# A hybrid decoder step on eight cores: the input projection moved into the pooling mixer's slots, the pre-stage and the delta rule spread over the convolutional FFN stages

**Profiler page.** One profiled execution on the slowest core, in us unless ns is written; L12 is line 12 of the kernel. 1 busy time (PEld: TensorE's weight loads), 2 busy tenths in 40 slices (PEclk: granted clock), 3 DMA queues, 4 the chain that ended last, 5 costly groups with the idle time before them and its releaser, 6 DMA issues.

```text
span 2614.9 us, 46951 instructions; the slowest of 8 cores (2597.5 to 2614.9 us)
## 1 busy us (share of the span) xinstructions
PE 1973.7 (75%) x14876; PEld 1264.6 (48%) x14876; DVE 1563.7 (60%) x3062; ACT 1167.4 (45%) x2144; POOL 948.9 (36%) x1035
## 2 busy tenths in 40 slices
PE   6277656686788688879698888698879566889498
PEld 4245345474445355446355446365546333456265
DVE  5245553764764684765684765674856645465574
ACT  3244553462563462564463664363555243143152
POOL 4231244441254442244442243423234434422621
PEclk9567878797899799899799989799989787989599
DMA  8772779497588387478367444146344187945243
GB/s 152 141 129 84 143 149 189 91 181 192 127 197 174 80 179 220 129 193 200 80 171 212 135 155 155 59 135 188 106 139 147 57 167 152 302 144 168 62 125 114
DMA packets 190381, 387.05 MB, mean 148 GB/s; under 512 B 30794, under 2 KB 99546, under 8 KB 189657
## 3 DMA queue, kind: packets, MB, share of 16 engines
q1 hardware_dynamic: 147072, 288.00, 35.1%
q0 software_dynamic: 43072, 96.06, 24.7%
HBM read 421.64 MB, written 66.79 MB: 187 GB/s over the span
## 4 chain that ended last, share of the span: by engine, by line
PE 42%; DVE 16%; issue 13%; DMA 12%; POOL 8%; ACT 8%; SPq 1%; DVEq 0%; ACTq 0%; POOLq 0%
PE pb L1258 19%; PE pb L1359 9%; DVE arena L1003 7%; DMA w<-WS 3%; POOL arena L1436 3%; PE pb L1782 3%; DMA arena<-scr 3%; DVE U L834 2%; DMA WS<-wts 2%; PE pb L1267 2%; PE pb L1769 2%; ACT arena L1870 1%; PE pb L918 1%; POOL arena L2018 1%; DMA yp<-arena 1%
## 5 line engine op out<-in xcount | busy, mean ns | idle before, releaser
L1003 DVE SCALAR_TENSOR_TENSOR arena<-pb,vecs_sb,arena 128x384 f32<-128x384 f32 (+2 forms) x1488 | 800.5, 570 | 357.3 <-ACT arena L1285 290.2
L1258 PE MATMUL pb<-U,WS 128*128 128x386 bf16 (+1 forms) x4224 | 783.8, 332 | 89.1 <-DVE arena L1003 61.5
L1258 PEld LDWEIGHTS pb<-U,WS 128*128 128x128 bf16 x4224 | 404.5, 101 | 342.6 <-issue 144.2
L1285 ACT ACTIVATE arena<-pb,vecs_sb 128x384 f32<-128x384 f32 (+1 forms) x528 | 344.0, 655 | 379.5 <-PE pb L1258 283.0
L1340 POOL TENSOR_TENSOR arena<-arena 128x384 bf16<-128x384 f32 (+1 forms) x264 | 253.9, 962 | 529.4 <-ACT arena L1300 329.4
L1870 ACT ACTIVATE arena<-pb 128x512 bf16<-128x512 f32 (+1 forms) x461 | 259.4, 580 | 295.7 <-PE pb L1782 231.1
L1359 PE MATMUL pb<-arena,WS 128*128 128x384 bf16 (+1 forms) x2112 | 362.1, 323 | 15.4 <-DVE arena L1003 12.3
L918 PE MATMUL pb<-U,WS 128*128 128x387 bf16 (+3 forms) x1536 | 283.4, 340 | 33.3 <-DVE U L834 13.6
L1359 PEld LDWEIGHTS pb<-arena,WS 128*128 128x128 bf16 x2112 | 205.0, 99 | 130.4 <-issue 22.6
L1954 DVE TENSOR_TENSOR arena<-pb,msk 128x512 bf16<-128x512 f32 (+1 forms) x238 | 155.7, 667 | 157.5 <-PE pb L1769 156.9
L1782 PE MATMUL pb<-arena 128*128 128x128 bf16 (+1 forms) x1472 | 152.0, 236 | 129.3 <-ACT arena L1870 94.7
(11 more groups left out here) (199 smaller groups left out, 2402.8 us busy)
## 6 DMA issues: line engine op xcount, KB each, us to landing
WS<-w SPq DMA_DIRECT2D x274, 512.0 KB, 4.3
WS<-wts POOLq DMA_DIRECT2D x116, 512.0 KB, 8.7
WS<-w SPq DMA_DIRECT2D x130, 352.0 KB, 3.7
w<-WS SPq DMA_DIRECT2D x49, 512.0 KB, 7.4
WS<-wts POOLq DMA_DIRECT2D x62, 352.0 KB, 8.0
arena<-scr SPq DMA_DIRECT2D x34, 512.0 KB, 8.1
w<-WS SPq DMA_DIRECT2D x32, 352.0 KB, 7.0
w<-wts POOLq DMA_DIRECT2D x16, 512.0 KB, 12.1
```

The lines of the kernel that those rows point to most:

```text
L1003: i = dve.e.scalar_tensor_tensor(out=out[:, off:off + m], in0=pb[:, off + tap:off + tap + m], scalar=w, in1=out[:, off:off + m], op0=ALU.m ...
L1258: ins = pe.e.matmul(pb[:, 0:n + 2], lhsT=w[:, ab, kc, :], rhs=xn[:, kc, 0:n + 2], start=(kc == 0), stop=(kc == 7))
L1285: act.e.activation(out=b["t0"][s % 6][:, 0:n], in_=self.ring.of(k, sg, "up", s)[:, 2:2 + n], func=AF.Identity, bias=self.vcol(fcb, fc), sc ...
```

**Starting point.**

- time, median of 3 runs: 2620.95 us (2616.14 to 2621.75)
- the profiled execution: 2616.46 us, span 2614.9 us on its slowest core
- spans of the 8 cores: 2597.5 to 2614.9 us
- TensorE busy: 1973.7 us (75%)
- VectorE / ScalarE / GpSimd busy: 1563.7 (60%) / 1167.4 (45%) / 948.9 us (36%)
- granted TensorE clock, mean: 0.867
- DMA: 387.05 MB, mean 148 GB/s

**Reference program.**

```python
D_MODEL, BATCH, SEQ, DEC_BATCH, DEC_SEQ, N_META = 1024, 8, 2048, 128, 8, 16
GDN_HEADS, GDN_DK, GDN_DV, D_FF = 8, 128, 128, 2816

def gdn_mixer(h, conv_prev, S0, w_in, conv_w, A_log, dt_bias, norm_w, w_out, chunk):
    proj = jnp.einsum('bld,de->ble', h, w_in)             # 1024 -> 4096 + 16
    qkv_c, conv_new = causal_dwconv(conv_prev, qkv, conv_w)
    qkv_c = jax.nn.silu(qkv_c.astype(jnp.float32))
...
    o, S = gated_delta_rule(q, k, v, g, beta, S0, chunk)
    o = o * lax.rsqrt(jnp.mean(o * o, axis=-1, keepdims=True) + EPS) * norm_w.astype(jnp.float32)
    o = o * jax.nn.silu(z.astype(jnp.float32)).reshape(B, L, GDN_HEADS, GDN_DV)
    out = jnp.einsum('ble,ed->bld', o.reshape(B, L, GDN_VAL).astype(h.dtype), w_out)
...
def pool_mixer(h, prev, start_pos, w_grp, scale):
...
    for gi, win in enumerate(POOL_WINDOWS):               # windows 2, 4, 8, 16
        wsum = csum[:, off:off + L, lo:hi] - csum[:, off - win:off - win + L, lo:hi]
        pooled = wsum / cnt - hf[..., lo:hi]
        outs.append(jnp.einsum('blc,ce->ble', pooled, w_grp[gi].astype(jnp.float32)))
...
def conv_ffn(h, prev, w_up, conv_w, conv_b, w_down):
    u = jnp.einsum('bld,df->blf', h, w_up)
    uc, buf = causal_dwconv(prev, u, conv_w)
    uc = uc + conv_b.astype(uc.dtype)
    a, b = uc[..., :D_FF], uc[..., D_FF:]
    return jnp.einsum('blf,fd->bld', jax.nn.silu(a) * b, w_down), buf
```

**Patch.** The input projection P of tile k+2 (not k+1) now shares 32 slots with the pooling mixer of tile k (stage B). The output projection, the rows out, layer 0's norm and layer 0's FFN of tile k form stage A; row loads and the norm ahead of P for tile k+2 lie in the slots of its up projection. Stage C is layer 1's FFN. The delta rule of a tile is woven into stage C of two tiles before and stage A of the tile before; that of the last tile, which holds the samples, also into stages B and C of the tile before. That of tile 1 goes into stage A of tile 0 alone, that of tile 0 beside the loads of tile 1. The residual tile and the normed tile get three buffers instead of two, weight slots go from eight to seven, a chunk's set of buffers from two to one: only the norm and gating of a chunk's output (B_OUT) run beside the next chunk, the state steps (B_STATE) stand behind that chunk's own. The norm sums keep one PSUM bank, P keeps five, the mixer two. The mixer's windows run from the widest to the narrowest, and its weight has a place of its own. Three of the six buffers for the samples' states move to the free residual tile. The other engines' lists are changed in the same way as TensorE's, of which the core is shown.

```diff
-R_PRE, R_P, R_UP, R_DN, R_ALONE = (0, 1, 4, 5, 6, 7), (0, 1, 2, 3, 4, 5, 6, 7), (0, 1, 2, 3), (0, 1, 2), (0, 1, 2, 4, 5, 6, 7)
-R_NMF, R_NML, R_A, R_B, R_SB = (3,), (2,), (4, 5), (6, 7), (4, 5, 6, 7)
+R_P, R_UP, R_DN, R_MIX, R_ALONE = (0, 4, 5, 6, 7), (0, 1, 2, 3), (0, 1, 2), (1, 2), (0, 1, 2, 4, 5, 6, 7)
+R_NM, R_A, R_B, R_SB, R_DECAY = (3,), (4, 5), (6, 7), (4, 5, 6, 7), (4, 5, 6, 7)
...
-NW = 8
+NW = 7
...
+LOAD_SLOTS = 31
+WIN_SLOT, MAP_SLOT = (13, 10, 5, 0), (17, 18, 15, 16, 12, 13, 7, 8)
+STATE_GROUPS = {"P": (0, 8, 16), "F0": (0, 8, 16, 24, 32, 40), "F1": (0, 8, 16, 22, 30, 38)}
...
-NCB = 2
...
     put(0, "P")
+    put(1, "P")
     for k in range(NTL):
-        put(k, "O")
-        if k + 1 < NTL:
-            put(k + 1, "P")
-        for s in ("U0", "D0", "M", "U1", "D1"):
+        for s in ("O", "U0", "D0"):
             put(k, s)
+        if k + 2 < NTL:
+            put(k + 2, "P")
+        put(k, "U1")
+        put(k, "D1")
     return out
...
-B_P = ["v0", "v1", "S0", "S1", "o0", "o1", "sq", "ms", "rs", "on", "t"]
+B_STATE, B_OUT = ["v0", "v1", "S0", "S1", "o0", "o1"], ["sq", "ms", "rs", "on", "t"]
...
     for j in range(n):
-        own = a_steps(lev(j))
-        mine = []
-        for s in own:
-            mine.append(("A", j, s))
+        late = [("B", j - 1, s) for s in B_OUT] if j else []
+        for i, s in enumerate(a_steps(lev(j))):
+            out.append(("A", j, s))
+            if i >= 1 and late:
+                out.append(late.pop(0))
             if s == "kk1" and j + 1 < n:
-                mine.append(("A", j + 1, "rows"))
+                out.append(("A", j + 1, "rows"))
             if s == "b20" and j + 1 < n:
-                mine.append(("A", j + 1, "prep"))
-        before = [("B", j - 1, s) for s in B_P] if j else []
-        lead, done = 6, 0
-        for i, s in enumerate(mine):
-            out.append(s)
-            while before and done < len(before) and i >= lead + done * max(1, (len(mine) - lead - 2) // len(before)):
-                out.append(before[done])
-                done += 1
-        out += before[done:]
-    return out + [("B", n - 1, s) for s in (B_S if jobs[-1][0] == "S" else B_P)]
+                out.append(("A", j + 1, "prep"))
+        if jobs[j][0] == "P":
+            out += [("B", j, s) for s in B_STATE]
+    return out + [("B", n - 1, s) for s in (B_S if jobs[-1][0] == "S" else B_OUT)]
...
-    LEAD, TRAIL = 13, 120
-    def woven(self, k, main, side):
-        weave(main, side, self.MAIN_SLOTS, len(self.sched[k + 1]) if k + 1 < NTL else 0, self.LEAD, self.TRAIL)
+    W_PRE = 8 * 13 + 3 * 9
+    W_FFN = 44 * 13 + 16 * 18 + 2 * 25
+    W_MIX = 32 * 14
+    TOTAL = {"A": W_PRE + W_FFN, "B": W_MIX, "C": W_FFN}
+    def parts(self, j):
+        n = len(self.sched[j])
+        if j == 1:
+            return [(0, "A", n)]
+        stages = [(j - 2, "C"), (j - 1, "A")] + ([(j - 1, "B"), (j - 1, "C")] if TILES[j].last else [])
+        whole, out, done, seen = sum(self.TOTAL[s] for _, s in stages), [], 0, 0
+        for k, s in stages:
+            seen += self.TOTAL[s]
+            out.append((k, s, n * seen // whole - done))
+            done = n * seen // whole
+        return out
+    def woven(self, k, stage, main, side):
+        for j in range(1, NTL):
+            for pos, (kk, s, steps) in enumerate(self.parts(j)):
+                if (kk, s) == (k, stage):
+                    weave(main, side[j], self.TOTAL[stage], steps, 40 if pos == 0 else 0, 30)
+                    return
+        for _ in main:
+            pass
...
     def tensor(self, e):
         pe, S = Eng(e), self.S
+        side = [self.pe_chunk(pe, j) for j in range(NTL)]
         pe.wait_ge(S["cst"], 1)
         pe.wait_ge(S["iniP"], "ones")
         pe.wait_ge(S["iniD"], "idb")
-        self.pe_load(pe, 0)
-        for dc in range(8):
-            self.pe_nm(pe, 0, "P", dc)
-        self.pe_proj(pe, 0)
-        for _ in self.pe_chunk(pe, 0):
+        for s in range(LOAD_SLOTS):
+            self.pe_load(pe, 0, s)
+        for _ in self.pe_proj(pe, 0, None):
             pass
+        self.pe_decay(pe, 0, 3)
+        weave((self.pe_load(pe, 1, s) for s in range(LOAD_SLOTS)), side[0], LOAD_SLOTS, len(self.sched[0]), 0, 0)
+        for _ in self.pe_proj(pe, 1, None):
+            pass
+        self.pe_decay(pe, 1, 3)
         for k in range(NTL):
-            self.pe_out(pe, k, 0, 4)
-            if k:
-                self.pe_final(pe, k - 1)
-            if k + 1 < NTL:
-                self.pe_load(pe, k + 1)
-            for a in (4, 6):
-                self.pe_out(pe, k, a, a + 2)
-                if k + 1 < NTL:
-                    for dc in range(2 * a - 8, 2 * a - 4):
-                        self.pe_nm(pe, k + 1, "P", dc)
-            if k + 1 < NTL:
-                self.pe_proj(pe, k + 1)
-            else:
-                for dc in range(8):
-                    self.pe_nm(pe, k, "F0", dc)
-            self.woven(k, self.pe_main(pe, k), self.pe_chunk(pe, k + 1))
-        self.pe_final(pe, NTL - 1)
+            self.woven(k, "A", itertools.chain(self.pe_pre(pe, k), self.pe_up(pe, k, 0), self.pe_down(pe, k, 0)), side)
+            self.woven(k, "B", self.pe_proj(pe, k + 2, k), side)
+            self.woven(k, "C", itertools.chain(self.pe_up(pe, k, 1), self.pe_down(pe, k, 1)), side)
+        for q in range(3):
+            self.pe_final(pe, NTL - 1, q)
...
-        return k <= kept_in(W_BASE[stage] + i)
+        return k == 0 or i < NW - 1 and k == 1 if stage == "P" else k <= kept_in(W_BASE[stage] + i)
...
-    def sp_load(self, sp, k):
+    def sp_rows(self, sp, k):
         S, stg = self.S, self.b["stg"]
-        if k == 1:
-            sp.wait_ge(S["zpe"], 0, "ss")
+        if 1 <= k <= 2:
+            sp.wait_ge(S["tr"], k - 1, "L", 7)
         elif k:
...
+    def pe_load(self, pe, k, s):
         S, stg, n = self.S, self.b["stg"], TILES[k].NT
-        pe.wait_ge(S["ldx%d" % (k % 2)], k, len(list(self.row_blocks(TILES[k]))) - 1)
-        for dc in range(8):
-            pb = self.ring.take(pe, R_PRE, (k, "L", dc), S[("evA", "evD")[dc % 2]], k, "L", dc)
+        if s < 8:
+            pe.wait_ge(S["ldx%d" % (k % 2)], k, len(list(self.row_blocks(TILES[k]))) - 1)
+            pb = self.ring.take(pe, R_UP, (k, "L", s), S[("evA", "evD")[s % 2]], k, "L", s)
             for b in range((n + 127) // 128):
                 m = min(128, n - b * 128)
-                i = pe.e.transpose(out=pb[:, b * 128:b * 128 + m], in_=stg[0:m, b, dc * 128:(dc + 1) * 128], identity=self.idf[0:m, 0:m])
-            i.then_inc(*S["tr"].mark(k, "L", dc))
...
+    def pe_proj(self, pe, k, km):
+        S, b = self.S, self.b
+        real = k < NTL
+        if real:
+            st = TILES[k]
+            xn, n = self.U[k % 3], st.NT
...
+            pe.wait_ge(S["hal"], k, "P")
         for idx, fc in enumerate(PFC):
...
+            if km is not None:
+                self.pe_mix(pe, km, idx)
+            if real:
+                w = self.pe_piece(pe, k, "P", idx // 2).rearrange("p (c f) -> p c f", f=256)
+                c0 = idx % 2 * 128
+                if fc < 24:
+                    pb = self.ring.take(pe, R_P, (k, "P", fc), S["cv"], k, "P", fc, 0)
+                    out, o = pb[:, 0:n + 3], 0
+                else:
+                    pb = self.ring.take(pe, R_P, (k, "P", fc), S["z"], k, fc)
+                    out, o = pb[:, 0:n], 3
                 for kc in range(8):
...
+                    pe.wait_ge(S["xn"], k, "P", kc)
+                    i = pe.e.matmul(out, lhsT=w[:, kc, c0:c0 + 128], rhs=xn[:, kc, o:n + 3], start=(kc == 0), stop=(kc == 7))
+                i.then_inc(*S["up"].mark(k, "P", fc))
...
+                if idx == 27:
+                    self.pe_decay(pe, k, 1)
+                if idx == 29:
+                    self.pe_decay(pe, k, 2)
+            yield 14
...
+            if l == 0 and k + 2 < NTL and 1 <= s <= LOAD_SLOTS:
+                self.pe_load(pe, k + 2, s - 1)
+            if l == 1 and k + 2 < NTL and s == 1:
+                self.pe_decay(pe, k + 2, 3)
...
+        for dc in range(8):
+            if MAP_SLOT[dc] == m:
+                gi, eo = dc // 2, dc % 2
+                pe.wait_ge(S["ldm"], k)
+                w = self.b["pw"].rearrange("p (g c e) -> p g c e", g=4, c=2)
+                pb = self.ring.take(pe, R_MIX, (k, "M", dc), S["x"], k, "M", dc)
+                for ci in range(2):
+                    for g in range(len(st.segs)):
+                        pe.wait_ge(S["pl"], k, g, 2 * gi + ci)
+                    i = pe.e.matmul(pb[:, 0:n], lhsT=w[:, gi, ci, eo * 128:(eo + 1) * 128], rhs=self.U[k % 3][:, 2 * gi + ci, 0:n], start=(ci == 0), stop=(ci == 1))
+                i.then_inc(*S["dn"].mark(k, "M", dc))
+        if m == 22:
+            for dc in range(8):
+                self.pe_nm(pe, k, "F1", dc)
+        if st.last and m == 23:
...
+    def pe_pre(self, pe, k):
         S, n = self.S, TILES[k].NT
-        j = len(self.jobs[k]) - 1
```

(152 more changed lines are left out.)

881 lines of the change are left out of this document (395 added, 486 removed).

**Effect.** The edit cost 3.2% of the run time.

The changed kernel takes 2702.77 us (median) against 2621.35 us: a ratio of 1.032, 95% interval 1.029 to 1.035, so 3.2% slower. The forecast was 2480 us. Ratios leave out executions in which one die ran at a lower granted clock; where too few are left for an interval, the text gives the times themselves.

A forecast was written before the change was run, and what follows sets the result against it. The prediction took waits between engines, not one engine, to bound the kernel where the change acts. Its terms, 116 + 20 + 35 - 30 = 141 us saved, gave about 2480 us, range 2400 to 2570.

The forecast's parts named there:

- What bounds the kernel: Where the change acts, waits between engines bound the kernel, not one engine; around one mixer TensorE is busy 31 of 60 us.
- The joint stage would save 41 us a tile and the moved delta rule cost 12: Mixer and projection of four tiles: 121 us become 80, plus 12 for delta work; 29 us a tile saved, 116 in all.
- Output projection and rows out, 5 us a tile: Output projection and rows out, 25 us with TensorE busy 19, would save 5 us a tile, 20 in all.
- The delta rule moved into the fuller FFN stages, 12 us a tile: Delta rule work moved out of the joint stage would lengthen the fuller FFN stages by 12 us a tile.
- The samples' delta rule, 35 us: Spread over more stages with early state loads, it would lose the 35 us wait for a state transfer.
- 30 us for fewer slots, one set of buffers and a packed tile 1: Cost of seven weight slots, exposed state steps and tile 1's delta rule in one stage: 30 us.
- The strongest way to the other side: Ordered lists hold up projection and FFN products: 11 us a tile lost, 44 for four, about 2665 us; slower at all 0.11.

**Why the prediction was wrong.**

The forecast was 141 us faster, 2480 us; the kernel became 3.2% slower, 2702.8 us against 2621. The main cause of the loss is where the change put the row loads. They stand in the slots of layer 0's up projection, and their transposes draw from the four PSUM banks of its products. Two users in turn halve the distance at which a bank comes round. In tiles 1 to 3 nearly every product of eight slots (seven of eight in tile 2) then waits for a convolution tap that stands in VectorE's list behind another, which needs ScalarE's eviction of the product just before: these slots take 29 to 32 us against 12.3 to 13.4. Taking the loads out of these slots gave back 71 us by the ratios to the kernel before on the same chip (1.005 against 1.032), 53 us by the times themselves, which come from two chips. Leaving them there and changing only their banks gave back some 50 us, and the eight slots fell to 18 to 19 us.

Without that loss there would still be no gain: with the loads taken out the kernel is 0.5% slower than the one before, not 5.4% faster. Where the forecast saw its gain, in the mixer and the projection laid over each other, it had 164 us and the traces have 65, of which the overlap itself gives 19.

- **What bounds the kernel (waits between engines, not an engine): right.** TensorE's busy time changed by 1% (1973.7 to 1992.5 us) while the span grew by 86 us.
- **The joint stage would save 41 us a tile and the moved delta rule cost 12: the first step that failed.** The sum set a stretch of 60 us, called the mixer, beside 61 us of projection and let the fuller engine's busy time, about 80 us, be the length. But the stretch held delta rule and 13 us of the next stage; the mixer's stage was 46 us. The joint stages took 100, 92, 98 and 127 us. Mixers and projections together fell from 482 to 417 us over four tiles: 65 us, not 164. And with the two run one after the other, the rest of the change in place, they take 436 us, so the overlap itself saves 19. In tile 2 mixer and projection apart take 38 and 64 us, laid over each other 97. No engine is near full in that stage (TensorE 62 and VectorE 68 of 97 us): each walks one list in order, and the projection's products stand behind products of the mixer that wait for VectorE's window means (14.3 us in tile 2's stage). So the projection moves at the mixer's pace; this last is read from the waits and was not tried by itself.
- **Output projection and rows out, 5 us a tile: outweighed by a cost put at nothing.** The stage ahead of the FFN, the projection not counted, fell from 170 to 161 us over all six tiles (by 22 us in tiles 1 to 4, while tile 0, with tile 1's delta rule in it, grew by 17). But the row loads that left it were counted as free where they went. Tile 2's up projection grew from 87 to 112 us, and to 82 with the loads out of it; as a block ahead of it they cost 13 or 14 us.
- **The delta rule moved into the fuller FFN stages, 12 us a tile: wrong in place.** With the loads out of the way the up projection of tile 2 takes 82 us, less than before, with more delta rule in it. The cost sits in tile 0, whose stage A got all three chunks of tile 1, 195 us against 135, and in layer 1's FFN of tiles 0 to 2, which grew by 31, 19 and 10 us. With 4 of 7 levels of the inverse left out, stage A of tile 0 falls by 31 us, in the kernel before by 4; taking out the loads shortens it by 17.
- **The samples' delta rule, 35 us: the gain was there and bigger.** The wait of 35.4 us for a state transfer fell to 21.9 us. From the output projection of tile 4 to that of tile 5 the time fell from 483 to 342 us. Of these 141 us, 80 were tile 5's input projection, and 13 or 14, by what a tile's row loads cost as a block, its loads; both now lie a tile earlier. So I estimate that 48 us are saved there.
- **30 us for fewer slots, one set of buffers and a packed tile 1: too small.** The one set and the new order alone cost about 13 us (ratio 1.005, 1.000 to 1.009), at the start, where nothing runs beside the delta rule. The packed stage of tile 0 grew by 60 us, 17 of them by the loads: more than the 30 us by itself. Seven weight slots were not tried alone.
- **The strongest way to the other side was near in its sizes and missed the cause.** It said that ordered lists would make products wait behind the mixer's windows and the delta rule, a loss in the FFN stages of 20 us a tile and a joint stage of 100 us, with 2665 us, and had a chance of 0.11 with all other ways to be slower. The joint stage took 92 to 127 us and stages A of tiles 1 to 3 grew by 22 to 29. That these sizes agree is partly luck, since it laid the FFN's loss to the mixer's windows and the delta rule. What it missed is the thing the products waited for: banks, which the diff shows in one word, the name of the ring from which a load takes its bank.

A second and smaller part of the loss is the decay rows of each chunk, which go to HBM and back. GpSimd waited 103.6 us for them, not 55.3, and in the stretch where layer 1's FFN of tile 0 begins the chain that ended last waited for them 14.3 and 20.9 us. Each tile's first chunk asks for its rows just as its stage begins. With one preparation step three levels later the kernel was 33 us faster by the ratios (1.020 against 1.032), 18 us by the times themselves. That this is also why layer 1's FFN grew in tiles 1 and 2 is likely, not shown: no run moved the first chunk's rows. The parts overlap, so they must not be added.

The Trainium skill, page "Perfetto Trace Analysis", section "Matmuls", says that independent groups of matmuls should rotate through different PSUM banks, so that clearing one overlaps the next group's products. By that rule, the trace agrees and adds a number: the products did rotate, through four banks, but with the loads between them at half the distance, and eight slots took 31.9 us in tile 2 where they had taken 12.7, so 4.0 us from one product group to the next instead of 1.6. With the loads in two other banks it was 2.3 us.

**What to carry to other kernels.**

A step that is moved into another stage's slots takes a turn in its ring of buffers too: count how many slots lie between two uses of a bank, and compare them with the lag of the reader. Here the last tap came two slots behind its product, and the bank was wanted again after two. Price an overlap by running the two stages apart in the new order, not by adding busy times of windows that hold a third stream. And when a side stream is laid over fewer stages, look first at the stage that gets the most of it: here stage A of tile 0, with a whole tile's delta rule in it, went from 135 to 195 us.

**What the runs showed that was not expected.**

- One word, two banks in place of four shared ones, was worth some 50 us of 2700; the transposes themselves are short, three in 0.50 us in the timeline.
- The joint stage ran at a granted clock of 0.81, with TensorE busy 62 of 97 us. The mixer alone, TensorE busy 10 of 38 us, ran at 0.53, near the lower level of 1.2 GHz, and the projection behind it, TensorE busy 51 of 64 us, at 0.88. The two in turn were only 5 us longer than together.
- The kernel with one set of chunk buffers was nearly as fast as with two wherever its delta rule was woven into other work: 6 us longer over all six tiles.
